# Output projection of a hybrid decoder block: second half row tile by row tile, merged rows split on other engines

## The edit

The first four `out` steps stay. The other four become two `last` steps, one for each row tile, which walk through all four weight units of the second half; those units are held until the second of them is done. ScalarE makes the high part of each merged group, and VectorE the low part one step later; only the adds remain on GpSimd. ScalarE takes one square root of a constant after the last `mem` step, into a scratch tile. The normalisation of a row tile follows its own products on VectorE, where before both tiles' sums came ahead of the first tile's scaling.

```diff
--- before.py
+++ after.py
@@ -1477,7 +1477,8 @@
     for f in range(FB):
         steps += [("ab", f, (U_AB + f,))] + after[f]
     steps += [("mem", f, (U_MEM + f // 2,)) for f in range(FB)]
-    steps += [("out", q, (U_OUT + q,)) for q in range(KT)]
+    steps += [("out", q, (U_OUT + q,)) for q in range(KT // 2)]
+    steps += [("last", t, tuple(range(U_OUT + KT // 2, units))) for t in range(QT)]
 
     weight_steps = [s for s in steps if len(s) == 3]
     last_job = {u: j for j, s in enumerate(weight_steps) for u in s[2]}
@@ -1512,6 +1513,7 @@
     merged = c.at(46, "merged", [P, FB, NQ])
     g_hi, g_lo = m_hi, m_lo
     lst = c.at(1.5 + 256 / 1024, "ln_stat", [P, QT, 6])
+    root = c.at(1, "ln_root", [P, 1])[:]
     L_SUM, _, L_NEG, L_SSQ, L_STD, L_RSTD = range(6)
     z = merged[:].rearrange("p f q -> p (f q)").rearrange("p (t d) -> p t d", t=QT)
     y, sq, ln_sb = late
@@ -1533,7 +1535,7 @@
     ab_added, merged_done = c.sem("ab_added"), c.sem("merged_done")
     g_high, g_low = c.sem("merged_high_done"), c.sem("merged_low_done")
     y_loaded, ln_loaded = c.sem("x_tok_loaded"), c.sem("ln_loaded")
-    product, summed, sums_added = c.sem("out_product"), c.sem("ln_summed"), c.sem("ln_sums_added")
+    summed, sums_added = c.sem("ln_summed"), c.sem("ln_sums_added")
     mean_done, ssq_done, std_done = c.sem("ln_mean_done"), c.sem("ln_ssq_done"), c.sem("ln_std_done")
     rstd_done, gained, shifted = c.sem("ln_rstd_done"), c.sem("ln_gained"), c.sem("ln_shifted")
     stored = c.sem("out_stored")
@@ -1611,6 +1613,13 @@
             three_passes(pe, ops[:, 0:NQ], [((v_hi[:, m, cols], v_lo[:, m, cols]), (wT_hi[:, m], wT_lo[:, m]))
                                             for m in range(MT)]).then_inc(pv_done, 1)
 
+        def out_product(half, t, k, w_hi, w_lo):
+            cols = slice(k % 2 * CH, (k % 2 + 1) * CH)
+            bank, rows = out_ps[QT * half + t][:], slice(t * P, (t + 1) * P)
+            pe.matmul(bank, g_hi[:, k, rows], w_hi[:, cols], start=(k == 0), stop=False)
+            pe.matmul(bank, g_hi[:, k, rows], w_lo[:, cols], start=False, stop=False)
+            return pe.matmul(bank, g_lo[:, k, rows], w_hi[:, cols], start=False, stop=(k == KT - 1))
+
         ring.wait_split(pe, ring.units - 2)
         ring.wait_split(pe, ring.units - 1)
         pe.wait_ge(sig.freed, BLOCKS * HEADS)
@@ -1619,7 +1628,7 @@
         pe.wait_ge(sig.summed, HEADS)
         for s in steps:
             what, i = s[:2]
-            if len(s) == 3:
+            if len(s) == 3 and what != "last":
                 w.wait_split(pe, s[2][-1])
             if what == "keys":
                 bank = ring_bank(bank_use[s[:2]][0])
@@ -1652,21 +1661,17 @@
                     (wk, (og_hi[:, CB + k], og_lo[:, CB + k]))
                     for k, wk in enumerate(w.blocks(s[2][0], blocks))])
             elif what == "out":
-                half, kp = divmod(i, KT // 2)
                 w_hi, w_lo = w.parts(s[2][0])
-                ks = (2 * kp, 2 * kp + 1)
-                at_end = i == KT - 1
-                for k, t in ([(k, t) for t in range(QT) for k in ks] if at_end else
-                             [(k, t) for k in ks for t in range(QT)]):
-                    if half == 0 and t == 0:
-                        pe.wait_ge(g_low, k + 1)
-                    cols = slice(k % 2 * CH, (k % 2 + 1) * CH)
-                    bank, rows = out_ps[QT * half + t][:], slice(t * P, (t + 1) * P)
-                    pe.matmul(bank, g_hi[:, k, rows], w_hi[:, cols], start=(k == 0), stop=False)
-                    pe.matmul(bank, g_hi[:, k, rows], w_lo[:, cols], start=False, stop=False)
-                    mm = pe.matmul(bank, g_lo[:, k, rows], w_hi[:, cols], start=False, stop=(k == KT - 1))
-                    if at_end and t == 0 and k == KT - 1:
-                        mm.then_inc(product, 1)
+                for k in (2 * i, 2 * i + 1):
+                    pe.wait_ge(g_low, k + 1)
+                    for t in range(QT):
+                        mm = out_product(0, t, k, w_hi, w_lo)
+            elif what == "last":
+                for q, u in enumerate(s[2]):
+                    w.wait_split(pe, u)
+                    w_hi, w_lo = w.parts(u)
+                    for k in (2 * q, 2 * q + 1):
+                        mm = out_product(1, i, k, w_hi, w_lo)
             else:
                 {"scores": scores, "turn": turn, "times_v": times_v}[what](i)
             if len(s) == 3:
@@ -1722,6 +1727,11 @@
                 high_turned(i)
             else:
                 high_output(i)
+            if what == "mem":
+                act.wait_ge(merged_done, i + 1)
+                act.activation(g_hi[:, i], merged[:, i], ACT.Copy).then_inc(g_high, 1)
+            if what == "mem" and i == FB - 1:
+                act.activation(root, eps, ACT.Sqrt)
         for t in range(QT):
             act.wait_ge(mean_done, t + 1)
             act.activation(sq, y[:, t], ACT.Square, bias=lst[:, t, L_NEG:L_NEG + 1],
@@ -1738,10 +1748,6 @@
             pool.wait_ge(mem_scaled, f + 1)
             pool.wait_ge(ab_added, f + 1)
             pool.tensor_tensor(merged[:, f], merged[:, f], prod[:, f % 2, 0], ALU.add).then_inc(merged_done, 1)
-            pool.wait_ge(merged_done, f + 1)
-            pool.tensor_copy(g_hi[:, f], merged[:, f]).then_inc(g_high, 1)
-            pool.wait_ge(g_high, f + 1)
-            pool.tensor_tensor(g_lo[:, f], merged[:, f], as_f32(g_hi[:, f]), ALU.subtract).then_inc(g_low, 1)
 
     def vector(dve):
         def maxima(h):
@@ -1809,6 +1815,10 @@
                         dve.wait_ge(merged_done, i - 1)
                     dve.tensor_tensor(prod[:, i % 2, 0], jps[bank_use[s[:2]][0] % JB][:, 0:NQ],
                                       merge_gates[2 * FB + i], ALU.mult).then_inc(mem_scaled, 1)
+                    for f in ([i - 1] if i else []) + ([i] if i == FB - 1 else []):
+                        dve.wait_ge(g_high, f + 1)
+                        dve.tensor_tensor(g_lo[:, f], merged[:, f], as_f32(g_hi[:, f]), ALU.subtract
+                                          ).then_inc(g_low, 1)
                 for u in split_after(j, True):
                     w.low(dve, u)
                 j += 1
@@ -1835,20 +1845,16 @@
                                      in1=out_ps[QT * half + t][:], op0=ALU.mult, op1=ALU.add,
                                      accum_out=s_(t, L_SUM + half)).then_inc(summed, 1)
 
-        dve.wait_ge(job_done, len(weight_steps) - KT // 2)
+        dve.wait_ge(job_done, len(weight_steps) - QT)
         for t in range(QT):
             add_out(0, t)
         for t in range(QT):
-            if t == 0:
-                dve.wait_ge(product, 1)
-            else:
-                dve.wait_ge(job_done, len(weight_steps))
+            dve.wait_ge(job_done, len(weight_steps) - QT + t + 1)
             add_out(1, t)
             dve.wait_ge(summed, QT + t + 1)
             dve.tensor_tensor(s_(t, L_SUM), s_(t, L_SUM), s_(t, L_SUM + 1), ALU.add).then_inc(sums_added, 1)
             dve.wait_ge(sums_added, t + 1)
             dve.tensor_scalar(s_(t, L_NEG), s_(t, L_SUM), -1.0 / D, None, ALU.mult).then_inc(mean_done, 1)
-        for t in range(QT):
             dve.wait_ge(mean_done, t + 1)
             dve.scalar_tensor_tensor(out=z[:, t], in0=y[:, t], scalar=s_(t, L_NEG), in1=ln_sb[:, 0],
                                      op0=ALU.add, op1=ALU.mult).then_inc(gained, 1)
```

## The program it belongs to

```python
merged = g_a * y_a + g_b * y_b + g_m * y_m      # y_m: the branch that attends to memory tokens
out = merged @ w_out                            # (2048, 1024) @ (1024, 1024)
return _layer_norm(DEEPNORM_ALPHA * x + out, ln_gain, ln_bias)
```

## Baseline

| | |
|---|---|
| time, median of 3 runs | 687.01 us (686.97 to 688.26) |
| the profiled execution's own time | 686.37 us |
| its span on the slowest core (core 4) | 684.6 us |
| spans of the 8 cores | 677.3 to 684.6 us |
| TensorE matmul busy | 621.1 us (91%) |
| VectorE busy | 406.0 us (59%) |
| ScalarE busy | 321.8 us (47%) |
| GpSimd busy | 157.9 us (23%) |
| mean granted clock of core 4 | 0.981 |

### One profiled run, no edit

One profiled execution on the slowest core, in us unless ns is written; L12 is line 12 of the kernel. 1 busy time (PEld: TensorE's weight loads), 2 busy tenths in 40 slices (PEclk: granted clock), 3 DMA queues, 4 the chain that ended last, 5 costly groups with the idle time before them and its releaser, 6 DMA issues. The chain is left out here.

```text
span 684.6 us, 10457 instructions; the slowest of 8 cores (677.3 to 684.6 us)
## 1 busy us (share of the span) xinstructions
PE 621.1 (91%) x4124; PEld 574.2 (84%) x4124; DVE 406.0 (59%) x681; ACT 321.8 (47%) x574; POOL 157.9 (23%) x114
## 2 busy tenths in 40 slices
PE   3999999999999999699999997889898988978983
PEld 2889899899899898589999996879888887978962
DVE  3453043043054584765666659989899957478544
ACT  4343033033043675545545476767677746354312
POOL 0000000000000000001010113798878842012840
PEclk9999999999999999999999999999999999999997
DMA  7787264863452423710010066367767325942411
GB/s 208 215 196 191 62 185 126 270 186 97 118 154 69 138 94 120 201 60 32 31 32 1 32 188 182 135 174 216 215 185 243 127 93 184 292 168 97 152 32 62
DMA packets 43168, 95.19 MB, mean 139 GB/s; under 512 B 2864, under 2 KB 19632, under 8 KB 40560
## 3 DMA queue, kind: packets, MB, share of 16 engines
q1 hardware_dynamic: 43120, 94.53, 46.6%
HBM read 76.69 MB, written 17.83 MB: 138 GB/s over the span
## 5 line engine op out<-in xcount | busy, mean ns | idle before, releaser
L694 POOL TENSOR_TENSOR ring_w_lo<-ring_w_raw,ring_w_hi 128x1024 fp32r<-128x1024 f32 x16 | 41.9, 2620 | 409.0 <-ACT ring_w_hi L688 408.9
L721 PE MATMUL job<-xo_hi,ring_w_hi 128*128 128x256 f32 x352 | 104.1, 296 | 5.4 <-POOL ring_w_lo L694 4.7
L722 PE MATMUL job<-xo_lo,ring_w_hi 128*128 128x256 f32 x352 | 100.1, 284 | 0.0
L723 PE MATMUL job<-xo_hi,ring_w_lo 128*128 128x256 f32 x352 | 100.1, 284 | 0.0
L721 PEld LDWEIGHTS job<-xo_hi,ring_w_hi 128*128 128x128 f32 x352 | 68.0, 193 | 8.5 <-POOL ring_w_lo L694 5.7
L722 PEld LDWEIGHTS job<-xo_lo,ring_w_hi 128*128 128x128 f32 x352 | 68.1, 193 | 1.0
L1413 POOL TENSOR_TENSOR w<-w,sb_keep 128x512 f32<-128x512 f32 x40 | 61.5, 1547 | 30.7 <-DVE sb_keep L1336 17.2
L694 DVE TENSOR_TENSOR ring_w_lo<-ring_w_raw,ring_w_hi 128x1024 fp32r<-128x1024 f32 x42 | 60.0, 1434 | 13.8 <-ACT ring_w_hi L688 13.6
L723 PEld LDWEIGHTS job<-xo_hi,ring_w_lo 128*128 128x128 f32 x352 | 67.7, 192 | 0.0
L688 ACT ACTIVATE ring_w_hi<-ring_w_raw 128x1024 fp32r<-128x1024 f32 x58 | 61.1, 1057 | 7.6 <-PE job L79 3.9
L1065 PE MATMUL turn<-ident,w 128*128 128x128 f32 x320 | 48.9, 275 | 8.8 <-POOL w L1413 4.4
(11 more groups left out here) (352 smaller groups left out, 1745.0 us busy)
## 6 DMA issues: line engine op xcount, KB each, us to landing
ring_w_raw<-in_w_gate SPq DMA_DIRECT2D x24, 512.0 KB, 4.2
ring_w_raw<-in_w_last SPq DMA_DIRECT2D x21, 512.0 KB, 4.4
ring_w_raw<-in_w_own SPq DMA_DIRECT2D x20, 512.0 KB, 3.5
x_raw<-in_xT SPq DMA_DIRECT2D x16, 512.0 KB, 6.2
vb<-v_stage SPq DMA_DIRECT2D x16, 512.0 KB, 3.7
sb_v<-vb SPq DMA_DIRECT2D x8, 1024.0 KB, 6.7
sb_k<-kb SPq DMA_DIRECT2D x14, 512.0 KB, 8.2
kb<-kv_w_raw SPq DMA_DIRECT2D x8, 512.0 KB, 4.5
```

The source lines that it names most:

```text
L694: dve.tensor_tensor(lo, self.raw[u % self.RAW], as_f32(hi), ALU.subtract).then_inc(self.low_done[u % 2], 1)
L721: pe.matmul(bank, wh, xh, start=(k == 0), stop=False)
L722: pe.matmul(bank, wh, xl, start=False, stop=False)
L723: mm = pe.matmul(bank, wl, xh, start=False, stop=(k == KT - 1))
```

## Timing with the edit

Faster: a run takes 0.71% less time than it did.

The changed kernel takes 684.22 us and the kernel before 688.26 us, each the median of seven executions. The ratio is 0.9929, 95% interval 0.9909 to 0.9949. That is faster by 3.5 to 6.3 us, 4.9 in the middle. The ratio compares fast executions only (each kernel had one slow one, at 729.46 and 731.97 us), so it is not the ratio of the two medians, which lie 4.0 us apart. The forecast gain was 7.4 us, 7.9 by its bare sum.

The account below looks back on a forecast made before the run. The prediction took GpSimd to bound the kernel where the change acts. From 687.0 us it took off 4.9 for the output products and 3.0 for the tail, giving 679.1, put at 679.6 us, range 677.6 to 682.6.

Parts of the forecast that it names:

- bare sum: Whole kernel: 687.0 - 4.9 - 3.0 = 679.1 us, before raising it to 679.6 for GpSimd's add.
- The main cause of the gain: First half of output products: they wait for GpSimd up to 657.1 us; without its splits, output products end 4.9 us earlier.
- The new loop: Memory steps: with only the add on GpSimd, every two take about 4 us; four loops from 636 end near 652.
- The doubt that GpSimd's add might often take 1.7 us: Memory steps: beside VectorE the add may take 1.7 us more often, so 679.6 us instead of 679.1.
- The weights for the second half: Second output half: four units split about 2.4 us after their slot frees, against 4.1 us of products; no wait forms.
- The tail: After the last product: first row tile finished under the second's products, leaving 4.4 us against 7.4, a gain of 3.0.
- The sum over the second tile's chain: Tail, last row tile: add 0.77, sums 0.35, square 1.34, root 0.30, reciprocal 0.17, shift 1.41; 4.4 us with hand-overs.

## Review

### Why the prediction was right on the merged rows and wrong on the tail

The kernel became faster, as forecast, but by 4.9 us and not by about 7.5: 684.2 us against a forecast of 679.6 with a range up to 682.6. The main cause of the outcome is that the split of the merged rows left GpSimd, which ended TensorE's wait for it and the lower clock that some cores had behind that wait (4.6 us together, mean over cores), while the row tiles gave nothing, because ScalarE held the first tile's normalisation back until TensorE's last product (3.2 us of the forecast missed).

Of the distance of 4.6 us to the forecast, that miss is the largest part. Another 1.3 us is the starting point: the median of the kernel before is 688.3 us over all seven executions and was 687.0 over the three that the forecast started from.

In what follows, the tail is the time from TensorE's last output product to the end of the last shift on VectorE, 7.4 us in the kernel before.

**The main cause of the gain: confirmed.** The forecast said that GpSimd, which made the add, the high copy and the low part of each merged group, held up TensorE at the first half of the output products, and that moving the last two to other engines would save 4.9 us up to the last output product. Moving the split alone, with nothing else of the change, gave a ratio of 0.9924 against 0.9929 for the whole change. From the first memory product to the last output matmul it took 31.87 us instead of 36.49 (mean over cores), 4.6 us less. The core that the forecast was worked out on had 36.70 us in the kernel before, and every core of the changed kernel has about 31.86. Three other cores of the kernel before had 35.5 us, as their clock did not fall behind the wait; there the gain was 3.7.

**The new loop: confirmed.** With only the add left on GpSimd, each two memory steps form a loop: product on VectorE, add on GpSimd, high part and a weight's high part on ScalarE, the weight's low part on VectorE. It was summed at about 4 us for two memory steps, from durations of the kernel before, and took 3.99 (642.01 to 646.00 us). The first output product was to start about 10 us behind the first memory product, and did so after 10.1 us (638.15 to 648.22), with TensorE busy to the end. The doubt that GpSimd's add might often take 1.7 us fell: all eight adds took about 0.77 us (four pairs of 1.51 to 1.55). VectorE's weight operation of 1.23 us no longer falls together with them, since it waits for ScalarE meanwhile.

**The weights for the second half: confirmed.** All four units are held until both row tiles have used them, and the forecast expected no wait for them. The last one's low part ended at 661.49 us, the first tile reaches it near 663.2 (648.22 us and 66 products of 0.227), and no gap stands between the 96 products.

**The tail: wrong, and this is the step that failed.** The forecast said "the first row tile is finished under the products of the second" and shortened the tail from 7.4 to 4.4 us. It stayed at 7.54. The sum over the second tile's chain was right; its premise, that the first tile's chain runs under the second tile's products, was not. ScalarE goes through the same list of steps as TensorE and waits for the end of each weight step, also of the two new ones in which it has no work. So the first tile's square waited until the second tile's last product: it could have started at 665.7 us and started at 670.09. With that wait alone removed, the tail took 4.36 us on every core, and the kernel 679.2 to 680.5 us. The kernel before held the hint, in these rows of VectorE and ScalarE:

```profile
672.44 0.15 DVE L1850 TENSOR_SCALAR ln_stat<-ln_stat 128x1 f32<-128x1 f32 x1
...
673.03 1.15 ACT L1727 ACTIVATE arena_a<-arena_a,ln_stat 128x1024 f32<-128x1024 f32 x1 [10.00 <-PE turn L1667]
```

The first tile's mean was there at 672.6 us, yet its square starts at 673.03, after 10.00 us of idle time that TensorE's last product ended. There the wait cost only 0.4 us, so it is easy to read past.

**What the tail's parts did.** With ScalarE's wait in place they nearly cancel. With the row tiles and the early table load, but VectorE in its old order (both tiles' sums first), the tail took 6.55 us, 0.86 less than the 7.41 before. The new order of VectorE, which puts the second tile's sum and square behind the first tile's shift, gave 0.99 us back: 7.54. In that new order the early load is worth 1.27 us, as the tail took 8.81 without it; in the old order VectorE's own work bounds the tail, so less of the load can be gained. The row tiles, the order and the early load without the moved split gave a ratio of 1.000 (0.9974 to 1.0027).

The Trainium skill's page "ScalarE: Activation LUTs", section "What ACT_TABLE_LOAD costs", gives 1283 ns for the load and about 1380 ns more for a drain at every switch. The trace agrees with the load, 1.28 us; the drain did not show here, as the tail grew by 1.27 us and no more when the load was put back on its path. The measurement decides.

### What to carry to other kernels

When work is reordered so that one tile can be finished under another's matmuls, follow every engine that takes part, not only the one whose order was changed: an engine that walks a shared list of steps waits at the new steps even when it has nothing to do in them. In the profile, look at what ended the idle time before the first operation of the tail; if it names an instruction of another tile, the overlap is not there. And when one engine's chain feeds TensorE at the end of a stage, sum the loop through all the engines that would share it: that sum, made of durations of the kernel before, held to a few per cent.

### What the runs showed of the hardware

The wait for GpSimd in the kernel before costs a second time on some cores only. In these windows of the kernel before, cores 0 and then 7, TensorE has nearly the same longest wait for GpSimd's low part (3.12 and 3.10 us):

```profile
645.00:650.00 5.00, 3.52 (x15) 2.26 (x13) 4.93 (x5) 2.12 (x2) 4.78 (x5) 1.00 0.33 106
650.00:655.00 5.00, 3.29 (x9) 2.60 (x10) 0.98 (x1) 0.00 (x0) 3.38 (x4) 0.71 0.00 0
```

```profile
645.00:650.00 5.00, 3.08 (x13) 1.87 (x11) 4.91 (x4) 2.12 (x2) 4.86 (x4) 1.00 0.29 105
650.00:655.00 5.00, 3.51 (x14) 2.65 (x15) 0.50 (x1) 0.20 (x1) 2.91 (x4) 1.00 0.01 3
```

On core 0 the granted clock fell to 0.71 of the 2.4 GHz in the stretch behind the wait, in the mean: there products start 0.43 us apart and not 0.23, which is the lower level of 1.2 GHz. On core 7 it did not fall. From the first memory product to the last output matmul they took 36.60 and 35.54 us. So the fall cost core 0 about 1.1 us, and the wait itself the rest of what the change gave back, 3.7 us (to 31.86). The program is the same on all cores, so it does not tell which core falls.

In three of the traces two neighbouring cores ran slower than the others of their die. Cores 2 and 3 of the kernel before stood at a granted clock of 0.81 in every window of 5 us from 625 to 670 us, while cores 0 and 1 were at 1.00 in most of them. In two of the kernels with the split moved, cores 6 and 7 did the same (mean clock 0.96). Such a pair took 37.5 us in the kernel before and 35.7 with the split moved, for the stretch from the first memory product to the last output matmul. So it gained 1.8 us where the others gained 3.7 to 5.0. With the slower TensorE, its longest wait for GpSimd in the kernel before was 0.9 us and not 3.1. No run tells why a pair is slower.

GpSimd's low part shows the price of VectorE beside it, in the kernel before on core 4:

```profile
637.79 1.22 DVE L694 TENSOR_TENSOR ring_w_lo<-ring_w_raw,ring_w_hi 128x1024 fp32r<-128x1024 f32 x1 [0.72 <-ACT ring_w_hi L688]
...
637.90 1.71 POOL L1744 TENSOR_TENSOR m_lo<-merged,m_hi 128x256 fp32r<-128x256 f32 x1
...
643.82 0.73 POOL L1744 TENSOR_TENSOR m_lo<-merged,m_hi 128x256 fp32r<-128x256 f32 x1
```

During the first of GpSimd's two rows, VectorE ran a weight's low part (637.79 to 639.01 us); the second, with none beside it, took 0.73 us. The Trainium skill's page "SBUF — State Buffer", section "SBUF: two separate sides", says that the two engines share a pair of ports as an exclusive lock, where the later one is blocked until the other is done; for a VectorE operation with two inputs in SBUF, as this one, that holds against a GpSimd operation that reads SBUF. The trace agrees: GpSimd ended 0.6 us behind VectorE's end, close to its 0.73 us alone.

The last transfers ended 3.8 us behind the last shift in the changed kernel and 4.3 us in the kernel before (mean over cores), though the same bytes are stored. The two kernels with the split on GpSimd have the longer time (4.30 and 4.24), the five with it moved the shorter (3.79 to 3.92). No run here tells why; it stays open.
